# A three-layer fp32 block on one core: branch and end of every engine reordered, and a seventeenth weight slot

## The edit

- `ringx` has seven slots instead of six. The room comes from four small tensors (`kk`, `rr`, `ri`, `ppT`), which are now closed before the experts' part is laid out, and from `wsl` and `rsl`, which now lie in dead columns of `smb`. The order of the other tensors there is changed.
- With it the slots come in another order: five of `ring`, four of `ringx`, two of `ring`, `xs`, three of `ringx`, two of `ring`.
- The test is turned: if the flag is 0, the end (`tail`) is the code of the first branch; the other branch holds the slow path and a second copy of the end. SyncE keeps its branch as it was.
- VectorE adds the four banks, and TensorE transposes, with the first half of the columns for both token tiles ahead of the second half.
- ScalarE makes the high part of three gate chunks ahead of its branch (two before, with a table load's dummy between them) and the fourth ahead of the evictions of the transposes (behind them before). VectorE makes the low part of the first ahead of its branch.

```diff
-NX = 6
+NX = 7
...
+        proom, kk, rr, ri, ppT = opened(("kk", [P, 2, 2, 24], F32), ("rr", [P, 2, 2, 24], F32), ("ri", [P, 2, 2, 24], I32),
+                                        ("ppT", [P, 2, 256], F32))
...
-        r1, S_, ScT, xg, ringx, ysh, ysl, xh, xl, smr, wsl, rsl, w10, wt10 = opened(
...
+        proom.close()
+        r1, ScT, S_, xg, smr, ringx, ysh, ysl, xh, xl, w10, wt10 = opened(
...
+        wsl, rsl = scr[:, 0:16], scr[:, 16:32]
...
 # TensorE
-            general(e, "PE")
-            norm_T("np2", added("moe"))
+            def tail():
+                for i, t in product(range(4), range(2)):
+                    emptied(q, "moe", t, i // 2)
+                    if t == 0:
+                        take("np2", i)
+                    for k in (2 * i, 2 * i + 1):
+                        w = tr(bank[use["np2", i][0]][:, (k % 2) * S + t * P:(k % 2) * S + (t + 1) * P], x[:, t, k * P:(k + 1) * P])
+                    if t == 1:
+                        w.then_inc(of(full, "np2", i), 1)
+                def gate_step(n, t, k, part):
...
+            either(e, "PE", q, Own(None), tail)
 # ScalarE
-            gate_hi(0)
-            warm()
-            gate_hi(1)
-            general(e, "ACT")
+            for c in range(3):
+                gate_hi(c)
+            def tail():
+                gate_hi(3)
                 for i in range(4):
                     b = filled(q, "np2", i)
...
-            for c in range(2, 8):
+                for c in range(4, 8):
                     gate_hi(c)
...
+            either(e, "ACT", q, own_a, tail)
 # VectorE
-            add_x("moe")
-            general(e, "DVE")
+            for n, t in product(range(2), range(2)):
+                o = x[:, t, n * 512:(n + 1) * 512]
+                b = filled(q, "moe", t, n)
+                tt(o, o, b[:, :], ALU.add).then_inc(of(drained, "moe", t, n), 1)
+            gate_lo(0)
+            def tail():
...
-            for c in range(8):
+                for c in range(1, 8):
                     gate_lo(c)
...
+            either(e, "DVE", q, own, tail)
 # all
         def general(e, who):
-            with e.If(asked[who] > 0):
-                b, n = use["moe", 1, 1]
...
+            b, n = use["moe", 1, 1]
...
+        def either(e, who, q, own, tail):
+            seen, was, used, at = dict(q.seen), own.n, list(turns), rot[0]
+            with e.If(asked[who] < 1):
+                tail()
+            q.seen, own.n, turns[:], rot[0] = seen, was, used, at
+            with e.Else():
+                general(e, who)
+                tail()
```

More of the change, by code:

```diff
@@ L123, in build @@
         ang = sb("ang", [P, 2, 24])
-        kk = sb("kk", [P, 2, 2, 24])
-        rr = sb("rr", [P, 2, 2, 24])
-        ri = sb("ri", [P, 2, 2, 24], I32)
         trig = sb("trig", [P, 2, 2, 24])
@@ L142, in build @@
         dg, rb = at2[:, 0, :], at2[:, 1, :]
-        ppT = sb("ppT", [P, 2, 256])
         ID = cst[:, C_ID:C_ID + P]
@@ L192, in build @@
         wroom.close()
-        r1, S_, ScT, xg, ringx, ysh, ysl, xh, xl, smr, wsl, rsl, w10, wt10 = opened(
[L194 to L197, removed]
+        proom.close()
+        r1, ScT, S_, xg, smr, ringx, ysh, ysl, xh, xl, w10, wt10 = opened(
+            ("ScT", [P, 4, S], F32R), ("S_", [P, 2, 2, S], F32R), ("xg", [P, 2, 8, S], F32), ("smb", [P, 3, 384], F32),
+            ("ringx", [P, NX, UW], F32), ("ysh", [P, DM], F32R), ("ysl", [P, DM], F32R), ("xh", [P, 2, DM], F32R),
+            ("xl", [P, 2, DM], F32R), ("w10", [P, 2, 10, 10], F32R), ("wt10", [P, 2, 2, 10], F32))
         hT = xg[:, 1, :, :]
         r1.close()
-        r1, gfl, _, gw2, gw3, hhp, hlp, sg, gw0 = opened(
-            ("gfl", [P, DM], F32), ("gap0", [P, DM], F32), ("gw2", [P, 2, 1024], F32R), ("gw3", [P, 10, 1024], F32R), *HH,
-            ("sg", [P, 2, 1024], F32), ("gw0", [P, 4, 1024], F32R))
+        r1, _, gfl, gw2, _, gw3, hhp, hlp, sg, gw0 = opened(
+            ("gap0", [P, DM], F32), ("gfl", [P, DM], F32), ("gw2", [P, 2, 1024], F32R), ("gap1", [P, 2048 + 1152], F32),
+            ("gw3", [P, 10, 1024], F32R), *HH, ("sg", [P, 2, 1024], F32), ("gw0", [P, 4, 1024], F32R))
         r1.close()
@@ L1399, in tensor @@
             scatter(9)
-            general(e, "PE")
-            norm_T("np2", added("moe"))
[L1405 to L1429, removed]
+            def tail():
[8 more added lines that the diff above has]
+                def gate_step(n, t, k, part):
+                    c = 4 * n + k // 2
+                    h, l = (v[:, k % 2 * 512:(k % 2 + 1) * 512] for v in gate_w[c])
+                    if part == 2:
+                        q.wait_ge(w_split, c_gate[0] + c + 1)
+                    elif part == 1:
+                        emptied(q, "np2", k // 2)
+                    else:
+                        q.wait_ge(w_hi, c_gate[0] + c + 1)
+                        q.wait_ge(s_hh, hsplit["np2"] + k + 1)
+                    v = (hhp, hlp, hhp)[part]
+                    w = mm(bank[use[("gate", n), t][0]][:, :], v[:, k, t * P:(t + 1) * P], (h, h, l)[part],
+                           k + part == 0, k == 7 and part == 2)
+                    if k == 7 and part == 2:
+                        w.then_inc(of(full, ("gate", n), t), 1)
+                for t in range(2):
+                    claim(2 * t, ("gate", 0), t)
+                for part, t, k in product(range(3), range(2), range(8)):
+                    gate_step(0, t, k, part)
+                for t in range(2):
+                    claim(2 * t + 1, ("gate", 1), t)
+                    for part, k in product(range(3), range(8)):
+                        gate_step(1, t, k, part)
@@ L1938, in scalar @@
                     act(ysh[:, n * 512:(n + 1) * 512], b[:, :], ACT.Copy, scale=wsl[:, i:i + 1]).then_inc(s_yh, 1)
-            gate_hi(0)
-            warm()
-            gate_hi(1)
-            general(e, "ACT")
[L1945 to L1949, removed]
-            for c in range(2, 8):
-                gate_hi(c)
@@ L1952, in scalar @@
[L1952 to L1973, removed]
+            for c in range(3):
+                gate_hi(c)
+            def tail():
+                gate_hi(3)
+                for i in range(4):
+                    b = filled(q, "np2", i)
+                    for j in range(2):
+                        k = 2 * i + j
+                        act(hhp[:, k, :], b[:, j * S:(j + 1) * S], ACT.Copy, scale=gain("np2", k)).then_inc(s_hh, 1)
+                for c in range(4, 8):
+                    gate_hi(c)
+                act(xs[:, 0, :], x[:, 0, :], ACT.Square, accum_out=st[:, 0:1]).then_inc(s_sq, 1)
+                def root(name, n):
+                    q.wait_ge(s_var, RV[name])
+                    act(st[:, 16:16 + n], st[:, 8:8 + n], ACT.Sqrt).then_inc(s_std, 1)
+                def sigmoid(t, n):
+                    b = filled(q, ("gate", n), t)
+                    act(sg[:, t, n * 512:(n + 1) * 512], b[:, :], ACT.Sigmoid,
+                        scale=rinv_of("np2", t)).then_inc(of(drained, ("gate", n), t), 1)
+                root("np2", 2)
+                q.wait_ge(s_rstd, RV["np2"])
+                for t, n in ((0, 0), (1, 0), (0, 1)):
+                    sigmoid(t, n)
+                q.wait_ge(s_sgm, 3)
+                act(xs[:, 0, :], x[:, 0, :], ACT.Square, accum_out=st[:, 0:1]).then_inc(s_sq, 1)
+                root("fin0", 1)
+                act(st[:, 61:62], cst[:, C_ONE:C_ONE + 1], ACT.Sigmoid)
+                sigmoid(1, 1)
+                warm()
+                root("fin1", 1)
@@ new lines, in vector, with gated, half, last @@
+            gate_lo(0)
+            def tail():
+                for i in range(4):
+                    b = filled(q, "np2", i)
+                    for j in range(2):
+                        k = 2 * i + j
+                        q.wait_ge(s_hh, hsplit["np2"] + 2 * i + 2)
+                        w = stt(hlp[:, k, :], b[:, j * S:(j + 1) * S], gain("np2", k), hhp[:, k, :].bitcast(F32), ALU.mult,
+                                ALU.subtract)
+                    w.then_inc(of(drained, "np2", i), 1)
+                for c in range(1, 8):
+                    gate_lo(c)
+                own.inc(ttr(xs[:, 1, :], x[:, 1, :], x[:, 1, :], ALU.mult, ALU.add, 0.0, st[:, 1:2]))
+                q.wait_ge(s_sq, SQ["np2"])
+                rinv("np2", 2, DM, rin[:, 14:16])
+                def gated(t, n):
+                    c = slice(n * 512, (n + 1) * 512)
+                    emptied(q, ("gate", n), t)
+                    emptied(q, "ple", t, n)
+                    own.inc(tt(sg[:, t, c], sg[:, t, c], ple[:, t, c], ALU.mult))
+                    tt(x[:, t, c], x[:, t, c], sg[:, t, c], ALU.add).then_inc(s_sgm, 1)
+                def half(n):
+                    c = slice(n * 512, (n + 1) * 512)
+                    q.wait_ge(s_sgm, 3 + n)
+                    own.inc(ttr(xs[:, 1, c], x[:, 1, c], x[:, 1, c], ALU.mult, ALU.add, 0.0, st[:, 1 + n:2 + n]))
```

(30 more changed lines are left out.)

## The program it belongs to

```python
def second_block(x, p, ...):
    ...
    x = x + concatenate([attn_out, ml_out]) @ w_o
    x = x + _hier_moe(_rmsnorm(x, norm_ffn_g), ...)          # 32 experts, 1024 -> 256 -> 1024, top 2
    hp = _rmsnorm(x, norm_ple_g)
    x = x + (p @ w_ple) * sigmoid(hp @ w_ple_gate)           # the gate: 256 x 1024 times 1024 x 1024
    return _rmsnorm(x, final_norm_g)
```

## The kernel as it stood

| | |
|---|---|
| median of 3 runs | 1020.54 us (1020.08 to 1022.52) |
| the profiled execution | 1018.97 us, span 1017.4 us |
| TensorE busy | 954.0 us (94%) |
| weight loads and the rest, HBM read | 222.50 MB, 220 GB/s over the span |
| the part behind the last scatter (975.5 us to the end) | 41.9 us |
| mean granted TensorE clock | 0.992 |

### Profiler output for the unedited kernel

The page is one execution under the profiler, slowest core; times in us unless marked ns, Lnnn a source line. Parts: engine busy times, 40 slices in busy tenths (PEclk is TensorE's granted clock), DMA queues, the critical chain, the costliest instruction groups (busy, mean ns, idle before and its releaser), DMA issues.

```text
span 1017.4 us, 14997 instructions
## 1 busy us (share of the span) xinstructions
PE 954.0 (94%) x5635; PEld 731.3 (72%) x5635; DVE 635.3 (62%) x1392; ACT 537.9 (53%) x976; POOL 84.0 (8%) x97
## 2 busy tenths in 40 slices
PE   6999899999999999999999999989899999887776
PEld 5776588888888877688888888768676655443345
DVE  4779768999846576769999846666785212110046
ACT  6758667666635565667666636765642111110054
POOL 0100001221100311001211101200000000000000
PEclk9999999999999999999999999999999999999989
DMA  8933346656655544356566563404759999999951
GB/s 274 387 120 125 108 127 194 194 168 206 205 192 181 185 146 125 97 163 197 167 206 200 177 190 124 156 16 167 279 218 378 404 415 420 420 421 421 420 197 41
DMA packets 99359, 224.58 MB, mean 221 GB/s; under 512 B 9535, under 2 KB 64210, under 8 KB 86994
## 3 DMA queue, kind: packets, MB, share of 16 engines
q1 hardware_dynamic: 99122, 223.04, 61.1%
q10 hardware_dynamic: 160, 0.53, 0.1%
HBM read 222.50 MB, written 1.05 MB: 220 GB/s over the span
## 4 chain that ended last, share of the span: by engine, by line
PE 76%; DVE 6%; SPq 6%; DMA 6%; ACT 4%; issue 2%; DVEq 0%; ACTq 0%
PE ps L560 72%; DMA ringx<-in_w_up_e_dram 5%; SPq L2978 5%; PE ps L564 4%; DVE wl L1982 1%; DVE smb L1996 1%; DMA ring<-in_w_in_even_dram 1%; SPq L2981 1%; ACT hh L1436 1%; ACT L1436 1%; ACT wh L1439 0%; DVE pb L1987 0%; SPq L2963 0%; ACT pb L1436 0%; ACT xs L1436 0%
## 5 line engine op out<-in xcount | busy, mean ns | idle before, releaser
L1982 DVE TENSOR_TENSOR wl<-ring,wh 128x1024 fp32r<-128x1024 f32 (+3 forms) x212 | 268.8, 1269 | 106.7 <-ACT wh L1439 105.3
L1439 ACT ACTIVATE wh<-ring 128x1024 fp32r<-128x1024 f32 (+3 forms) x212 | 222.4, 1052 | 105.5 <-PE ps L560 101.0
L560 PE MATMUL ps<-hx,wh 128*128 128x512 f32 (+1 forms) x720 | 245.0, 389 | 0.1
L560 PE MATMUL ps<-hx,wl 128*128 128x256 f32 x704 | 194.6, 277 | 0.0
L560 PEld LDWEIGHTS ps<-hx,wh 128*128 128x128 f32 x720 | 134.0, 188 | 30.4 <-issue 0.6
L560 PEld LDWEIGHTS ps<-hx,wl 128*128 128x128 f32 x704 | 132.3, 188 | 0.0
L560 PE MATMUL ps<-wh,hh 128*128 128x512 f32 (+3 forms) x192 | 78.9, 411 | 3.6 <-DVE wl L1982 3.5
L2923 POOL TENSOR_TENSOR fs<-fs,rt 128x256 f32<-128x256 f32 x44 | 52.3, 1209 | 356.2 <-ACT fs L1436 356.2
L560 PE MATMUL ps<-ring,xg 128*32 128x256 f32 (+1 forms) x576 | 73.3, 381 | 7.9 <-DMA ring<-in_w_up_e_dram 5.7
L560 PE MATMUL ps<-wl,hh 128*128 128x512 f32 (+3 forms) x192 | 74.3, 387 | 0.0
L560 PE MATMUL ps<-wh,hl 128*128 128x512 f32 (+3 forms) x192 | 72.9, 387 | 0.0
(11 more groups left out here) (318 smaller groups left out, 1681.7 us busy)
## 6 DMA issues: line engine op xcount, KB each, us to landing
ring<-in_w_up_dram SPq DMA_DIRECT2D x88, 512.0 KB, 4.7
ring<-in_w_down_dram SPq DMA_DIRECT2D x22, 1024.0 KB, 5.1
ring<-in_w_up_e_dram SPq DMA_DIRECT2D x20, 1024.0 KB, 13.2
ring<-in_w_down_e_dram SPq DMA_DIRECT2D x18, 1024.0 KB, 20.6
ring<-in_w_gate_e_dram SPq DMA_DIRECT2D x16, 1024.0 KB, 13.1
ringx<-in_w_gate_e_dram SPq DMA_DIRECT2D x14, 1024.0 KB, 12.3
ring<-in_w_in_odd_dram SPq DMA_DIRECT2D x12, 1024.0 KB, 5.2
ringx<-in_w_down_e_dram SPq DMA_DIRECT2D x12, 1024.0 KB, 20.6
```

Source lines behind the costliest of these rows:

```text
L560: return e.matmul(o, l, r, start=start, stop=stop)
L1439: return e.activation(o, i, ACT.Copy)
L1982: return e.tensor_tensor(o, a, b, op)
```

## On the chip

Change in run time: -0.99%.

The kernel after takes 1011.06 us (median of 4 runs, 1008.5 to 1011.97), against 1020.31 us for the kernel before beside it. The medians differ by 9.25 us. The ratio, which goes by the means, is 0.9901 with a 95% interval of 0.9879 to 0.9922, so the kernel is about 1% (10.1 us) faster. The profiled execution took 1011.97 us, with a span of 1010.4 us; it is the slowest of the four runs.

The account below looks back on a forecast made before the run. It took the DMA engines as the limit in the experts' part and a chain behind the end; 2.3 + 6.5 - 0.3 = 8.5 us gave 1012.0 us, between 1009.3 and 1015.2.

Parts of the forecast that it names:

- its term for the end: Behind the experts: with fall-through and reordered halves, TensorE's run of gate products comes earlier, by 6.5 us.
- its term for the slot: Experts' weight loads: one more 1.05 MB unit in idle DMA time, 2.5 us less to load, about 2.3 us arriving.
- The pause is the jump: Between TensorE's last scatter and its transposes: the 5.13 us without visible wait are the jump over the slow path.
- The sum: ScalarE behind the experts: fourth gate chunk about 1 us, eight evictions 3.04 us, high part complete at about 981.3 us.
- The faster transposes: TensorE behind the last scatter: with halves reordered, transposes run from about 975.6 to about 977.3 us.
- The new jump at the end: End of each engine's code: a new jump, mostly covered by the output store, costs 0.3 us.
- The other side: End's code fetched wherever it lies, new jump as long, slot bringing nothing: about 1022.9 us; chance of slower 0.03.

## Review

### Why the prediction was right

The kernel was forecast at 1012.0 us, from 2.3 us for a seventeenth weight slot and 6.2 us for the end behind the experts, 8.5 us together, and it took 1011.06 us: 9.25 us less by the medians, 10.1 us by the ratio. The main cause of the measured gain is the end: with the end alone changed and sixteen slots kept, the kernel took 1013.03 us, a ratio of 0.9923 (0.9907 to 0.9940), which is 7.9 us of the 10 us that the ratio of the whole change gives. With the test of the branch turned alone, which takes away a pause of 5.13 us in front of the end, a jump over code that never runs, it was 4.5 us; with the orders changed alone it was 3.3 us. The slot alone gave 1.7 us (ratio 0.9983, 0.9972 to 0.9994). That the forecast came so near is in part luck: its term for the end was too small, its term for the slot lies above what the slot alone gave, and the two offset each other in part.

**The pause is the jump: right.** The forecast read the 5.13 us without a visible wait, between TensorE's last scatter and its transposes, as the jump over the slow path's code. Three runs bear that out. With the test turned and nothing else changed, the pause was gone and the kernel 4.5 us faster (0.9956). With the orders changed and the jump left, the pause was 5.14 us. With the jump left and the slow path's code left out behind it, the pause was gone too. So neither the test nor a taken jump costs this; a jump to far code does. In all three traces with the pause, a 16 KB code packet starts 2.6 us behind the last scatter's end and lands 1.45 to 1.47 us ahead of the first transpose; in the five traces without the pause no code is fetched there. Weight loads keep the DMA engines at full share in these 2.6 us (1.00 to 1.05), so how much of the pause is a wait behind them is not shown. That this packet is TensorE's own is argued from its place in time, since the trace does not name its owner. The Trainium skill, "Runtime: NRT & Kernel Launch", section "Instruction fetch mechanics", says that a taken branch whose target lies outside the pages at hand has to wait for a DMA fetch of the target; the traces agree, with 5.13 us for it here and none for the near target. For the test itself the Trainium skill, "Advanced Engine Details and Errata", section "Control Flow Timing", has about 108 ns for a compare and branch; no run here shows it, since with the short jump the first transpose starts at 977.98 us, before the last scatter has ended at 978.14 us.

**The size of the end: 1.2 to 1.6 us too small.** The term that was mis-sized is the time at which TensorE has 66 gate products to go: the forecast had it 6.0 us behind the scatter's end instead of 12.55 us, a gain of 6.5 us. In the kernel after it is about 4.4 us behind it (72 products end 19.7 us behind the scatter, less 66 times 0.231 us, from the 15.26 us that 66 took before), a gain of about 8.1 us. The sum let ScalarE start its fourth chunk of the gate weights only when the transposes were done. In fact this chunk waits for no transpose: ScalarE makes all four in one piece, 3.89 us from 2.2 us ahead of the scatter's end, without the two table loads of 1.28 us each that stood behind the first and the second chunk before. So the high parts are complete 4.6 us behind the scatter instead of the 5.8 us of the sum. Measured as the part behind the scatter the end's gain is 41.9 less 34.5 us, which is 7.4 us with sixteen slots, and 7.8 us in both traces of the whole change; timed, it is 7.9 us with an interval of 6.1 to 9.5 us. The turned test (4.5 us alone) and the orders (3.3 us alone) hardly overlap: alone, the turned test leaves TensorE waiting 1.90 us for ScalarE's chunk, with a stretch at a lower granted clock (0.66 over 5 us) behind it that cost 1.7 us, and the orders alone leave the jump.

**The faster transposes: the number near, the reason wrong.** The forecast gave the 16 transposes 1.7 us instead of 3.68 us and named for it only the reordering by halves; it did not speak of the clock. They took 2.23 us. With the test turned and the orders of before they took 2.33 us, with the orders changed and the jump left 3.47 us. So the missing pause made them faster, and with it the clock (1.00 in the 10 us behind the scatter, before 0.71), and the reordering hardly.

**The new jump at the end: near, but not tested by itself.** The forecast took off 0.3 us. From VectorE's last instruction to the end of the span it was 2.6 us before and 3.0 us in both traces of the kernel after (2.8 us with the end alone or the test alone changed). No run shows that the jump is the difference.

**The slot: right in its mechanism, its size within the noise.** The forecast was one unit less to load behind the idle time, 2.5 us, of which 2.3 us should arrive. At the first of the 16 DMA engines 2.4 us arrive, in all three traces with seventeen slots. But a unit has landed only when the last engine has its part, and there the three traces show 1.9, 0 and 0.6 us. The lag of the last engine behind the first was 2.9 to 3.1 us with sixteen slots and 3.6 to 5.5 us with seventeen. Timed, the slot brought 1.7 us alone (0.6 to 2.9), which does not rule out the 2.3 us; as a step from the end alone to the whole change the ratios give 2.3 us (0.9901 over 0.9923), but their intervals allow anything from nothing to 5 us. The two traces of the whole change, with the largest lags, are of executions among the slower of their runs (1011.97 and 1011.9 us, where the fastest took 1008.5 and 1009.86 us), so the lag need not be as large in the others. Why the lag is larger with the slot stays open. Steps in it come near code packets of 16 KB, which take about 1.05 us where a weight packet of 8 KB takes 0.31 us (in the kernel after the lag goes from 3.9 to 5.5 us around the code packet at 946.97 us). But such packets raise it by only 0.1 to 0.3 us in the kernel before (at 923 and 948 us), and no run took them away.

**The other side did not come.** The forecast's strongest way to a slower kernel was that code would have to be fetched for the end wherever it lies. With the end directly behind the test, TensorE did not stop for it in any of the four traces.

### What to carry to other kernels

A pause in front of a block of code that shows no waited-for engine, directly behind a branch, is worth checking against the code packets in the DMA record. If they fit, put the usual case directly behind the test, and the rare one and a copy of what follows in the other branch. Once the pause is gone, look at what the other engines did in it; here ScalarE could use that time only with its work moved ahead of the branch. A slot more was worth about its bytes at the rate of the loads here, where the loads run full up to the end and stand idle at the start, but count on the last DMA engine, not on the first or the mean.

### What the runs showed of the hardware

- With the pause of 5.13 us TensorE's granted clock was lower: 0.71 in the mean from 975.5 to 985.5 us in the kernel before, part of that stretch at 1.2 GHz, and the 16 transposes took 3.68 us. In the two other traces with the pause it was 0.66 from 976 to 986 us. Without the pause the kernel after has 1.00 (2.4 GHz) from 976 to 986 us and 2.23 us for the transposes. The windows of both, before first:

```profile
975.50:985.50 10.00, 4.87 (x21) 4.47 (x20) 2.94 (x7) 5.03 (x11) 0.00 (x0) 0.71 0.41 151
```

```profile
976.00:986.00 10.00, 9.78 (x47) 7.19 (x46) 9.76 (x16) 9.98 (x18) 0.00 (x0) 1.00 0.17 65
```

- The 16 DMA engines do not keep step in the long stretch of full load in the experts' part: when the first engine had finished its part of the last up unit of 1 MB, the last one took 2.9 to 5.5 us more, in eight traces.
- A jump over far code cost TensorE 5.12 to 5.14 us in three traces: 2.6 us to the start of a 16 KB code packet, 1.1 us for it and 1.45 to 1.47 us to the first instruction. In the 2.6 us the DMA share was 1.00 to 1.05 in all three; no run shows what the jump costs while the DMA engines are idle. Falling through, or a jump over one wait, cost nothing that the traces show.
